# Weights laid out by the host in 128x4096 float32 blocks and gate weights block-diagonal; the casts still go DRAM to DRAM

## The edit

The host hands over two tensors in place of six. `wf` holds all weights as float32 in the order of the 26 blocks, so that a cast reads one contiguous block of 128 x 4096 and writes one; `bd` holds both gate weights in their block-diagonal form, 128 x 2048, zeros included (1 MB instead of 0.5 MB). A cast is one DMA with rows of 16 KB in and 8 KB out; before, it read rows of 512 B (`w_in` blocks 2 to 6, four DMAs each), 2 KB (`w_in` blocks 0 and 1, and `w1`) or 4 KB (`w_out`, `w2`). GpSimd issues the first ten casts ahead of everything else and no longer clears the gate buffer or waits for VectorE between them. `pv` is loaded behind the first two tiles of x. The MLP casts stay where they were.

```diff
-                e.dma_start(out=pv[:], in_=pv_d).then_inc(d_pv, 16)
...
                         if c == 0 and i == 1:
+                            e.dma_start(out=pv[:], in_=pv_d).then_inc(d_pv, 16)
                             e.dma_start(out=gbc[0][:], in_=gmix_d.partition_broadcast(128)).then_inc(d_g[0], 16)
-                            for k, w_d in enumerate((wa_d, wx_d)):
-                                wv = w_d.rearrange("(j h) i k -> h i j k", h=2)
-                                e.wait_ge(g_set, 8 + k)
-                                e.dma_start(out=bdst[0:64, :, 0:64], in_=wv[0]).then_inc(d_bd[0], 16)
-                                e.dma_start(out=bdst[64:128, :, 64:128], in_=wv[1]).then_inc(d_bd[1], 16)
+                            e.dma_start(out=bdst, in_=bd_d.rearrange("p (a c) -> p a c", c=128)).then_inc(d_bd, 16)
...
                 for k, bd in enumerate((bda, bdx)):
-                    e.wait_ge(d_bd[0], 16 * (k + 1))
-                    e.wait_ge(d_bd[1], 16 * (k + 1))
-                    e.tensor_copy(out=bd[:], in_=bdst).then_inc(v_set, 1)
+                    e.wait_ge(d_bd, 16)
+                    e.tensor_copy(out=bd[:], in_=bdst[:, 8 * k:8 * k + 8, :]).then_inc(v_set, 1)
...
                 def cast(n):
-                    dst = ws_d[n]
-                    if n < 2:
-                        c0 = ORDER28[4 * n] * 128
-                        e.dma_start(out=dst.rearrange("p (k c) -> p k c", k=8), in_=win_v[:, :, c0:c0 + 512]).then_inc(d_cast[n], 16)
-                    elif n < 7:
-                        dv = dst.rearrange("p (k c) -> p k c", k=8)
-                        for i in range(4):
-                            c0 = ORDER28[4 * n + i] * 128
-                            e.dma_start(out=dv[:, :, i * 128:(i + 1) * 128], in_=win_v[:, :, c0:c0 + 128]).then_inc(d_cast[n], 16)
...
+                    e.dma_start(out=ws_d[n], in_=wf_d[n]).then_inc(d_cast[n], 16)
+
+                for n in range(10):
+                    cast(n)
...
-                e.memset(bdst, 0.0).then_inc(g_set, 1)
-                for n in range(2):
-                    cast(n)
-                e.wait_ge(v_set, 6)
-                e.memset(bdst, 0.0).then_inc(g_set, 1)
-                for n in range(2, 10):
-                    cast(n)
```

More of the change, by code:

```diff
@@ L206, in build @@
     x_d = nc.dram_tensor("x", [SEQ, D], F32, kind="ExternalInput").ap()
[L207 to L212, removed]
+    wf_d = nc.dram_tensor("wf", [NBLK, 128, 4096], F32, kind="ExternalInput").ap()
+    bd_d = nc.dram_tensor("bd", [128, 2048], F32, kind="ExternalInput").ap()
     pv_d = nc.dram_tensor("pv", [128, NPV], F32, kind="ExternalInput").ap()
@@ L218, in build @@
     ws_d = nc.dram_tensor("ws", [NBLK, 128, 4096], BF16, kind="Internal").ap()
[L219 to L222, removed]
     with contextlib.ExitStack() as es:
@@ L276, in build @@
         psT = banks[4][:].bitcast(BF16)
-        bdst = gl[:, 0:2, :].rearrange("p a (b c) -> p (a b) c", c=128)
-        d_pv, d_bd = sem("d_pv"), [sem("d_bd0"), sem("d_bd1")]
+        bdst = gl[:, 0:4, :].rearrange("p a (b c) -> p (a b) c", c=128)
+        d_pv, d_bd = sem("d_pv"), sem("d_bd")
         d_g = [sem(f"d_g{i}") for i in range(3)]
@@ L319, in load_mix @@
                         blk = n % 10
-                        e.wait_ge(d_cast[blk], 64 if blk < 7 and blk > 1 else 16)
+                        e.wait_ge(d_cast[blk], 16)
                         slot, _ = ring(n, NMIX)
@@ L334, in load_x @@
                     e.dma_start(out=X[b][m][:], in_=x_d[r0:r0 + 128, :]).then_inc(d_x[b][m], 16)
-                e.dma_start(out=pv[:], in_=pv_d).then_inc(d_pv, 16)
-                started = False
                 for kind, c, i in PLAN:
@@ L909, in _pack_params, with _weight_blocks, _block_diagonal @@
     return pv
+def _weight_blocks(w_in, w_out, w1, w2):
+    blocks = []
+    wv = w_in.reshape(8, 128, 28, 128).transpose(1, 0, 2, 3)
+    for n in range(7):
+        blocks.append(wv[:, :, ORDER28[4 * n:4 * n + 4], :].reshape(128, 4096))
+    wv = w_out.reshape(3, 4, 128, 1024)
+    for n in range(3):
+        blocks.append(wv[n].transpose(1, 0, 2).reshape(128, 4096))
+    wv1 = w1.reshape(8, 128, 8, 512)
+    wv2 = w2.reshape(8, 4, 128, 1024)
+    for q in range(4):
+        for j in (2 * q, 2 * q + 1):
+            blocks.append(wv1[:, :, j, :].transpose(1, 0, 2).reshape(128, 4096))
+        for j in (2 * q, 2 * q + 1):
+            blocks.append(wv2[j].transpose(1, 0, 2).reshape(128, 4096))
+    return np.ascontiguousarray(np.stack(blocks))
+def _block_diagonal(w_a, w_x):
+    out = np.zeros((128, 2, 8, 128), np.float32)
+    for i, w in enumerate((w_a, w_x)):
+        for h in range(2):
+            out[64 * h:64 * h + 64, i, :, 64 * h:64 * h + 64] = w[h::2].transpose(1, 0, 2)
+    return out.reshape(128, 2048)
 def kernel(x, norm_mix_g, w_in, conv_w, rnn_conv_w, rnn_conv_b, w_a, b_a, w_x, b_x, lru_lambda,
@@ L918 @@
     shared = {
-        "w_in": f(w_in)[0], "w_out": f(w_out)[0], "w1": f(w_mlp_in)[0], "w2": f(w_mlp_out)[0],
-        "w_a": f(w_a)[0], "w_x": f(w_x)[0], "pv": pv,
+        "wf": _weight_blocks(f(w_in)[0], f(w_out)[0], f(w_mlp_in)[0], f(w_mlp_out)[0]),
+        "bd": _block_diagonal(f(w_a)[0], f(w_x)[0]), "pv": pv,
         "g_mix": f(norm_mix_g)[0], "g_mlp": f(norm_mlp_g)[0], "g_fin": f(final_norm_g),
```

## What the kernel has to compute

```python
h = rmsnorm(x, norm_mix_g)
u = h @ w_in                                        # 1024 x 3584
gate_b, gate_c, v, x_r, g = split(u)                # 512, 512, 512, 1024, 1024 columns
y_conv = gate_b * causal_dwconv(gate_c * v, conv_w) # 3 taps
xr = causal_dwconv(x_r, rnn_conv_w) + rnn_conv_b    # 4 taps
y_rnn = rg_lru(xr, w_a, b_a, w_x, b_x, lam) * gelu(g)   # gates: 16 heads of 64 x 64
y = concat[rmsnorm(y_conv), rmsnorm(y_rnn)]
x = x + y @ w_out                                   # 1536 x 1024
z = square(relu(rmsnorm(x) @ w_mlp_in))             # 1024 x 4096
x = x + z @ w_mlp_out                               # 4096 x 1024
out = rmsnorm(x)
```

## Where the time went without the edit

| what | value |
|---|---|
| time, median of two runs | 1959.09 us (1958.35 to 1959.84) |
| the profiled execution: its time, span of its slowest core | 1955.06 us, 1953.5 us |
| spans of the eight cores | 1934.1 to 1953.5 us |
| PE / ACT / DVE / POOL busy, share of the span | 82% / 50% / 45% / 25% |
| PE busy and granted clock, 0 to 72 us | 4.05 us, 1.00 |
| the same, 72 to 290 us | 111.28 us, 0.73 |
| the same, 500 to 713 us (a stretch in the middle, as long as one chunk) | 191.01 us, 0.96 |
| a 1024 KB load of the mixer ring, median from issue to landing | 6.6 us |
| software DMA queue (casts), 4 to 30 us: packets, MB, share of the 16 engines | 2001, 2.02, 60.4% |
| the same, 34 to 56 us | 7521, 1.90, 102.5% |
| software DMA queue, whole span | 37008, 27.27, 13.1% |

### One profiled run, no edit

One profiled execution on the slowest core, in us unless ns is written; L12 is line 12 of the kernel. 1 busy time (PEld: TensorE's weight loads), 2 busy tenths in 40 slices (PEclk: granted clock), 3 DMA queues, 4 the chain that ended last, 5 costly groups with the idle time before them and its releaser, 6 DMA issues.

```text
span 1953.5 us, 26220 instructions; the slowest of 8 cores (1934.1 to 1953.5 us)
## 1 busy us (share of the span) xinstructions
PE 1608.2 (82%) x7680; PEld 713.7 (37%) x7680; DVE 873.5 (45%) x1047; ACT 980.0 (50%) x1747; POOL 479.5 (25%) x630
## 2 busy tenths in 40 slices
PE   0454449889988898889988898889988898889997
PEld 0211223334433443334433443334433343334443
DVE  0134323555355534555355535555355544564412
ACT  0366325663466545664566545664466545662312
POOL 3122002330123213331223212330223212231331
PEclk9967769999999999999999999999999998999999
DMA  8999999833542445333552345333542435332442
GB/s 108 238 145 143 169 199 175 192 142 108 204 180 91 151 168 216 126 118 120 211 187 101 137 173 216 127 132 112 204 178 90 151 154 189 134 129 88 171 172 87
DMA packets 83609, 299.53 MB, mean 153 GB/s; under 512 B 28304, under 2 KB 38544, under 8 KB 56848
## 3 DMA queue, kind: packets, MB, share of 16 engines
q1 hardware_dynamic: 46464, 270.60, 39.6%
q0 software_dynamic: 37008, 27.27, 13.1%
HBM read 308.33 MB, written 44.04 MB: 180 GB/s over the span
## 4 chain that ended last, share of the span: by engine, by line
PE 46%; ACT 15%; DVE 14%; issue 14%; POOL 5%; DMA 4%; DVEq 1%; ACTq 1%; POOLq 0%; SPq 0%
PE bank L527 14%; PE bank L515 13%; PE bank L449 10%; PE bank L493 7%; DVE s_acc L696 6%; ACT s_tr L534 5%; POOL s_ti L881 3%; DVE s_acc L748 3%; DVE s_ti L744 2%; ACT s_ybf L534 2%; ACT s_acc L534 2%; DMA s_mring<-ws 2%; DMA s_gl<-w_a 1%; PE bank L399 1%; ACT s_ysq L534 1%
## 5 line engine op out<-in xcount | busy, mean ns | idle before, releaser
L515 PE MATMUL bank<-s_hTb,s_fring 128*128 128x512 bf16 x2048 | 480.4, 391 | 0.0
L527 PE MATMUL bank<-s_fring,s_z 128*128 128x512 bf16 x2048 | 474.6, 382 | 4.5 <-POOL s_z L895 2.3
L449 PE MATMUL bank<-s_hTa,s_mring 128*128 128x512 bf16 x1792 | 452.6, 402 | 17.4 <-DMA s_mring<-ws 14.2
L895 POOL TENSOR_TENSOR s_z<-s_rt 128x512 bf16<-128x512 f32 x256 | 308.1, 1207 | 576.8 <-ACT s_rt L534 576.2
L813 DVE TENSOR_TENSOR s_x<-bank,s_x 128x512 f32<-128x512 f32 x256 | 174.9, 688 | 396.9 <-PE bank L527 396.8
L515 PEld LDWEIGHTS bank<-s_hTb,s_fring 128*128 128x128 bf16 x2048 | 204.8, 100 | 255.9 <-issue 30.7
L527 PEld LDWEIGHTS bank<-s_fring,s_z 128*128 128x128 bf16 x2048 | 196.5, 98 | 230.9 <-issue 14.7
L449 PEld LDWEIGHTS bank<-s_hTa,s_mring 128*128 128x128 bf16 x1792 | 180.3, 102 | 243.1 <-issue 61.6
L534 ACT ACTIVATE s_rt<-bank 128x512 f32<-128x512 f32 x256 | 150.8, 592 | 234.2 <-PE bank L515 226.6
L696 DVE SCALAR_TENSOR_TENSOR s_acc<-s_xh,s_pv,s_acc 128x512 f32<-128x512 f32 x192 | 169.8, 884 | 139.4 <-ACT s_acc L534 99.0
L493 PE MATMUL bank<-s_mring,s_ybf 128*128 128x512 bf16 x768 | 180.6, 387 | 6.8 <-DMA s_mring<-ws 6.8
(11 more groups left out here) (73 smaller groups left out, 1321.0 us busy)
## 6 DMA issues: line engine op xcount, KB each, us to landing
s_fring<-ws SPq DMA_DIRECT2D x128, 1024.0 KB, 6.8
s_mring<-ws SPq DMA_DIRECT2D x80, 1024.0 KB, 6.6
s_xin<-x SPq DMA_DIRECT2D x32, 512.0 KB, 5.8
s_x<-x SPq DMA_DIRECT2D x32, 512.0 KB, 7.4
ws<-w POOLq DMA_DIRECT2D x16, 1024.0 KB, 150.6
y<-s_x SPq DMA_DIRECT2D x32, 512.0 KB, 5.2
ws<-w_in POOLq DMA_DIRECT2D x20, 256.0 KB, 49.9
ws<-w_out POOLq DMA_DIRECT2D x3, 1024.0 KB, 66.0
```

Source lines behind the costliest of these rows:

```text
L449: mm = e.matmul(banks[pos % 2][:], lhsT=wv[:, k, k0:k0 + 128], rhs=hTa[:, k, :], start=(k == 0), stop=(k == 7))
L515: mm = e.matmul(bank[:], lhsT=wv[:, k, f0:f0 + 128], rhs=hTb[:, k, :], start=(k == 0), stop=(k == 7))
L527: mm = e.matmul(bank[:], lhsT=zb[:, f, m * 128:(m + 1) * 128], rhs=wv[:, f % 4, n * 512:(n + 1) * 512], start=(f == 0), stop=(f == 7))
L895: e.tensor_tensor(out=zb[:, i % 8, :], in0=rt[n % NRT][:], in1=rt[n % NRT][:], op=ALU.mult).then_inc(g_z, 1)
```

## Timing with the edit

Change in run time: +3.5%.

The kernel became slower: 2026.96 us median of two executions (2025.91 to 2028.01) against 1959.09 us; ratio 1.0346, 95% interval 1.0302 to 1.0391. All eight cores moved together (spans 2018.0 to 2024.0 us, before 1934.1 to 1953.5). In some executions the cores of one half of the chip, or of both, ran at a lower clock and the time was some per cent longer; the ratios and their intervals leave those out.

A forecast was written before the change was run, and what follows sets the result against it. The first 290 us, with DMA full and PE mostly waiting, were to change; afterwards PE sets the pace, unchanged. 20 us at the first product plus 22 us from later waits made 42: 1959 - 42 = 1917 us, range 1885 to 1957.

The forecast's parts named there:

- half of the DMA: Start, gate load: hardware queue gets 4.04 MB in 50 us, so 2.5 MB in 31 us; load taken at 30 us.
- 20 us of gain at the first product: Start of the path: first product with `w_in` at 52 us instead of 72.04, counted as 20 us gained.
- a line through two packet sizes: All casts: 1 KB took 125 ns, 256 B 48 ns; long rows make casts about 170 us of 16 engines, not 256.
- The late waits: Three load waits of 15.84, 15.98, 17.45 us: casts through before them, giving back up to 29 us, counted as 22.
- The rival: Start: ten casts queued with long packets take DMA from loads; about 1999 us; chance 0.06 for slower by over 2%.
- 9 MB of x and gains: In the rival, stands ahead of the fourth mixer block, which arrives some 50 us late, waits at the end kept.

## Review

### Why the prediction was wrong

Forecast: 1917 us, range 1885 to 1957, 42 us gained. Measured: 2026.96 us, 68 us lost.

**The main cause.** The casts and the loads share the DMA engines, and while both have packets to send, they take turns packet by packet: in the kernel after 192 cast packets went beside 192 load packets between 60 and 100 us. In the kernel before it was the same, 814 beside 814 from 12 to 20 us, but there a cast packet was 1 KB and took 0.13 us of an engine (83.2% x 16 x 8 us / 814). The contiguous layout on both sides of the cast let its rows be joined into data packets of 32 KB, 3.0 us in the mean with the small ones, and while these were queued, a load's row of at most 8 KB waited for one of them each time. With nothing changed but the layout of the source, so that runs of 1 KB were written, in the same order and number of DMAs, the kernel took 1937.16 us instead of 2026.96, ratio 0.9873 to the kernel before. Which casts matter was told apart by giving short runs to one group alone: with short ones in the ten at the start only, 2029.72 us (ratio 1.0353, nothing regained); in the 16 MLP casts only, ratio 1.0154. The MLP casts' packets alone thus bring the whole loss; those of the first ten alone bring a part. The two do not add, because the path joins the loads ahead of the first `wo` product. With long MLP packets, of 8 or 32 KB, that product started at 311 to 325 us in all four kernels that had them, about when the casts ran out, however early the start had been.

**The step that failed.** The prediction gave the hardware queue "half of the DMA", 4.04 MB in 50 us, so 2.5 MB in 31 us, and from this the gate load at 30 us and the first product at 52. It took a share by bytes from a stretch with short cast packets and carried it to long ones. The share goes by packets: between 60 and 100 us the loads had 1.18 MB of 5.37. The gate load arrived at 100 us and the first product at 121.47.

**The path at the start.** The prediction also counted 20 us of gain at the first product as 20 us of time. With the casts left as they were, the gate part of the change alone (one load of 1 MB, `pv` behind x) brought the first product to 42.10 us, better than the 52 forecast, but the first MLP step gained only 8.7 us. In the kernel before the chain ran past that product: from 31 to 95 us it lay on GpSimd, which was issuing the casts of `w_in` and `w_out`, with pauses of 10.99 and 32.22 us, and VectorE's first tap waited for a copy behind them until 95.14 us (86.47 with the gate part alone). The prediction has no term for this.

**The price of a cast.** The prediction drew a line through two packet sizes (256 B in 48 ns, 1 KB in 125 ns) and had all casts at 170 us of the 16 engines instead of 256. They measured 237 us with joined rows, 222 us with rows of 8 KB (11.0% of 2017.6 us) and 257 us with runs of 1 KB. In these kernels a cast thus cost about 7 GB/s of output on an engine (27.26 MB over 16 x 237 us gives 7.2), and the best of the layouts tried took 14% less than runs of 1 KB. The line failed already on the kernel before: with 22 ns for a packet and 0.1 ns for a byte, its 37008 packets and 27.27 MB come to 222 us, where its profile has 256. The two points were taken beside different loads and did not carry an extrapolation by a factor of 32.

**The late waits.** 22 us were to come back from three waits of 15.84, 15.98 and 17.45 us because the casts would be done before them. They were not: the casts ran until about 308 us. The first of the waits grew to 53.58 us. The other two did shrink, because by then the casts were over, but behind a wait that had cost more. In the kernel with runs of 1 KB they are 13.38, 11.18 and 13.85 us, 10.9 us less in all than before. Most of the rest of its gain comes from the start: the first product came 27.9 us earlier, of which 21.1 us were lost again before the first of these waits.

**The rival.** The prediction named the right mechanism as the way it could fail (ten casts queued at once with long packets take the DMA from the loads), at 1999 us, a figure whose terms it does not give, and with a chance of 0.06 for slower. Its place was wrong: it put the wait at the fourth mixer block, behind "9 MB of x and gains" (by the loads issued, 6 MB of x and gains and three mixer blocks of 1 MB). That wait did not occur, since the gate load was so late that the first ten casts were done by 108 us, before those loads were issued at 110 us; it does occur when the packets are 8 KB, 40.88 us. And it looked at the first ten casts only, not at the sixteen issued between 141 and 242 us. The chance was far too small for a mechanism that the trace of the kernel before already bore out: while it loaded the first gate matrix, two loads of 128 KB in rows of 256 B, 814 cast packets went beside 814 load packets from 12 to 20 us, and the path waited 26.74 us for those 256 KB.

**The order of the casts.** With long packets, casting two blocks first and the rest behind the gate copy gave 1.0359, ten first 1.0346: within the intervals no difference. With short packets, the casts of before in their old order (gate part alone) gave 0.9906, and contiguous casts in runs of 1 KB, ten first, 0.9873. The intervals overlap, but these two were measured side by side, and the executions compared took 1942.24 to 1945.13 us and 1935.42 to 1938.12 us. Form and order together were worth some 7 us; no run tells the two apart.

### What to carry to other kernels

Before making a background transfer contiguous, ask who shares the engines with it: look at packets per queue, not only at bytes, because a latency-bound load gets one row for each packet of the background stream. Here short runs (1 KB written) on the bulk casts were the good choice, and long rows on the loads: beside the same casts, 1 MB of gate weights in rows of 8 KB landed in 13.5 us, where two loads of 128 KB in rows of 256 B had taken a median of 24.6. Weights laid out by the host left the kernel 68 us slower with joined rows; with a source order that keeps the runs apart they came with some 7 us of gain beyond the gate part. And a gain at the start counts only as far as the next point where the path waits for something else: 74 us gained there vanished in one wait, and 21 of 30 us behind an engine that was busy issuing DMAs.

### What the runs showed of the hardware

- The two DMA queues took turns packet for packet while both had packets to send, at the three sizes of cast packets looked at: 814 to 814 with casts of 1 KB beside rows of 256 B (kernel before, 12 to 20 us), 487 to 487 with casts of 8 KB (source rows padded, 60 to 100 us), 192 to 192 with casts of 32 KB (kernel after, 60 to 100 us).
- A cast from DRAM to DRAM with both sides contiguous was sent as 32 data packets of 32 KB per 1 MB block, across the rows; 16 elements of padding per source row brought it back to 128 packets of 8 KB (counts 1248 and 3744, each with 16 completions per block). The Trainium skill, page "DMA: Bandwidth & Descriptors", section "SWDGE vs HWDGE vs iDMA", gives a packet as 4096 B preferably and names it as the point where an engine changes its queue. The counts here, 192 to 192, show the whole recorded packet of 32 KB as the unit that took turns, eight times that size.
- The cast's throughput barely depended on its run: 257, 222 and 237 us of the 16 engines for runs of 1 KB, 8 KB and 32 KB, beside the loads of these kernels.
- Granted clock of PE in the kernel after: 1.00 up to the first products, 0.56 between 240 and 300 us, where PE did 8.91 us of work in 60 us, near the lower of its two levels (1.2 GHz is 0.50), and 0.97 from 360 to 420 us, where it did 52.61. No kernel here tells what the lower clock cost; the rest behind the first MLP step is 1648 to 1652 us in all of them.
